# Casting and splitting four sums of weight blocks in one operation each

**Trace summary.** How to read it: one execution, slowest core, us unless ns; L and a number is a source line. 1 busy time by engine, 2 the same in 40 slices (tenths; PEclk the granted TensorE clock), 3 DMA queues, 4 the chain that set the end, 5 groups by cost and what they waited for, 6 DMA issues and landing times.

```text
span 1780.4 us, 21837 instructions
## 1 busy us (share of the span) xinstructions
PE 1750.2 (98%) x7826; PEld 1438.0 (81%) x7826; DVE 1352.1 (76%) x1332; ACT 945.9 (53%) x1029; POOL 71.3 (4%) x49
## 2 busy tenths in 40 slices
PE   8999999999999999999999999999999999999998
PEld 6777888787888888788888877888888888888886
DVE  7999999999964444655686568999999999854444
ACT  6655655555554344556654456565555555644442
POOL 5000000000000000100000016000000000000000
PEclk9999999999999999999999999999999999999999
DMA  6566665565585556665565656665656565666554
GB/s 229 201 201 198 193 202 196 193 206 188 172 288 191 181 177 221 190 210 169 165 198 167 208 159 234 193 209 189 205 194 200 195 197 192 211 222 213 198 184 149
DMA packets 136240, 351.14 MB, mean 197 GB/s; under 512 B 8172, under 2 KB 10356, under 8 KB 135284
## 3 DMA queue, kind: packets, MB, share of 16 engines
q1 hardware_dynamic: 136148, 350.32, 60.1%
q10 hardware_dynamic: 32, 0.01, 0.0%
HBM read 346.10 MB, written 4.19 MB: 197 GB/s over the span
## 4 chain that ended last, share of the span: by engine, by line
PE 77%; DVE 12%; issue 6%; POOL 2%; ACT 2%; DMA 1%; DVEq 0%; SPq 0%; ACTq 0%
PE ps L1211 15%; PE ps L1213 15%; PE ps L1212 15%; PE ps L1313 11%; PE ps L1315 10%; PE ps L1314 10%; DVE u_lo L927 4%; DVE t_lo L950 2%; DVE tsum L940 1%; DVE tsum L938 1%; POOL x L479 1%; DVE w_lo L821 1%; PE ps L1308 1%; ACT w_hi L526 1%; ACT t_hi L625 1%
## 5 line engine op out<-in xcount | busy, mean ns | idle before, releaser
L821 DVE TENSOR_TENSOR w_lo<-raw,w_hi 128x1024 fp32r<-128x1024 f32 x316 | 397.0, 1261 | 347.0 <-ACT w_hi L526 343.1
L526 ACT CAST w_hi<-raw 128x1024 fp32r<-128x1024 f32 x320 | 335.2, 1053 | 391.5 <-PE ps L1213 343.9
L927 DVE TENSOR_TENSOR u_lo<-u_raw,u_hi 128x1536 fp32r<-128x1536 f32 (+1 forms) x160 | 321.6, 2021 | 5.2 <-ACT u_hi L617 2.5
L1211 PE MATMUL ps<-w_hi,hT_hi 128*128 128x512 f32 x832 | 324.3, 390 | 0.8 <-DVE w_lo L821 0.8
L1213 PE MATMUL ps<-w_hi,hT_lo 128*128 128x512 f32 x832 | 323.8, 389 | 0.0
L1212 PE MATMUL ps<-w_lo,hT_hi 128*128 128x512 f32 x832 | 323.6, 389 | 0.0
L625 ACT CAST t_hi<-tsum 128x1024 fp32r<-128x1024 f32 x160 | 163.3, 1051 | 249.7 <-DVE tsum L940 133.0
L617 ACT CAST u_hi<-u_raw 128x1536 fp32r<-128x1536 f32 (+1 forms) x160 | 270.8, 1696 | 46.1 <-DMA u_raw<-in_ffn_w_up 23.9
L1313 PE MATMUL ps<-u_hi,xT_hi 128*128 128x512 f32 x640 | 251.4, 393 | 5.9 <-DVE u_lo L927 5.3
L1315 PE MATMUL ps<-u_hi,xT_lo 128*128 128x512 f32 x640 | 249.6, 390 | 0.0
L1314 PE MATMUL ps<-u_lo,xT_hi 128*128 128x512 f32 x640 | 249.4, 390 | 0.0
(11 more groups left out here) (141 smaller groups left out, 2011.5 us busy)
## 6 DMA issues: line engine op xcount, KB each, us to landing
raw<-in_ffn_w_down SPq DMA_DIRECT2D x176, 512.0 KB, 4.2
u_raw<-in_ffn_w_gate SPq DMA_DIRECT2D x80, 1024.0 KB, 5.0
u_raw<-in_ffn_w_up SPq DMA_DIRECT2D x80, 1024.0 KB, 5.0
raw<-in_w_in SPq DMA_DIRECT2D x80, 512.0 KB, 3.8
raw<-in_w_out SPq DMA_DIRECT2D x32, 512.0 KB, 4.1
raw<-in_ffn_w_gate SPq DMA_DIRECT2D x16, 512.0 KB, 4.9
raw<-in_ffn_w_up SPq DMA_DIRECT2D x16, 512.0 KB, 4.4
resid<-in_x SPq DMA_DIRECT2D x8, 256.0 KB, 8.0
```

Source lines behind the costliest of these rows:

```text
L526: sc.copy(w_hi[:, s], raw[:, s]).then_inc(hi_ready, 1)
L821: ve.tensor_tensor(w_lo[:, s], raw[:, s], w_hi[:, s].bitcast(f32), ALU.subtract).then_inc(lo_ready, 1)
L927: ve.tensor_tensor(unit(u_lo, p)[:, 0:n], unit(u_raw, p)[:, 0:n], unit(u_hi, p)[:, 0:n].bitcast(f32), ALU.subtract).then_inc(unit_lo, 1)
L1211: te.matmul(dst, xh, w_hi[:, s, k], start=start and k == 0, stop=False)
```

**Old kernel.**

- median of 3 runs: 1782.39 us (1781.9 to 1783.36)
- profiled execution: time, span: 1782.38 us, 1780.4 us
- TensorE busy (PE): 1750.2 us, 98%
- VectorE busy (DVE): 1352.1 us, 76%
- ScalarE busy (ACT): 945.9 us, 53%
- casts to t_hi (L625, ACT): 160 of 1051 ns
- subtractions to t_lo (L950, DVE): 160 of 1220 ns
- mean granted TensorE clock: 0.998

**Task.**

```
def swiglu(x, w_gate, w_up, w_down):
    return (jax.nn.silu(x @ w_gate) * (x @ w_up)) @ w_down

f = swiglu(rmsnorm(h, ffn1_pre_g[l]), ffn1_w_gate[l], ffn1_w_up[l], ffn1_w_down[l])
h = h + 0.5 * rmsnorm(f, ffn1_post_g[l])
...                                     # mixer
f = swiglu(rmsnorm(h, ffn2_pre_g[l]), ffn2_w_gate[l], ffn2_w_up[l], ffn2_w_down[l])
h = h + 0.5 * rmsnorm(f, ffn2_post_g[l])
```

**Modification.** The cast of the four sums and the subtraction are each one operation of 4 x 512 columns per partition, in place of two of 2 x 512. The first cast no longer starts when U1 and U2 are there, but when all four sums are; TensorE waits once for the whole t_lo, ahead of the first product with a sum, in place of once for each part. The order of the operations on every engine, and the buffers, stay.

```
             def sums_hi(f, q, p):
...
-                for h in range(2):
-                    act.wait_ge(sums_done, lin(q, 3 * NS, 3 * (NS * HALVES * f + n) + 2 + h))
-                    sc.copy(t_hi[:, 2 * h:2 * h + 2], tsum[:, (q[1] * NS + n) % 2, 2 * h:2 * h + 2]).then_inc(t_hi_done, 1)
+                act.wait_ge(sums_done, lin(q, 3 * NS, 3 * (NS * HALVES * f + n + 1)))
+                sc.copy(t_hi[:], tsum[:, (q[1] * NS + n) % 2]).then_inc(t_hi_done, 1)
...
             def sums_lo(f, q, p):
...
-                for h in range(2):
-                    dve.wait_ge(t_hi_done, lin(q, 2 * NS, 2 * (NS * HALVES * f + n) + h + 1))
-                    ve.tensor_tensor(t_lo[:, u, 2 * h:2 * h + 2], tsum[:, u, 2 * h:2 * h + 2],
-                                     t_hi[:, 2 * h:2 * h + 2].bitcast(f32), ALU.subtract).then_inc(t_lo_done, 1)
+                dve.wait_ge(t_hi_done, seven_count(f, q, n))
+                ve.tensor_tensor(t_lo[:, u], tsum[:, u], t_hi[:].bitcast(f32), ALU.subtract).then_inc(t_lo_done, 1)
...
                 three(bank(M3), form("S4"), *raw_of(B22), first, False)
-                pe.wait_ge(t_lo_done, lin(q, 2 * NS, 2 * (NS * HALVES * f + n) + 1))
+                pe.wait_ge(t_lo_done, seven_count(f, q, n))
...
-                pe.wait_ge(t_lo_done, lin(q, 2 * NS, 2 * (NS * HALVES * f + n) + 2))
                 if emptied:
                     pe.wait_ge(evac, lin(q, EVAC, done + 7))
                 three(bank(M4), a22, *sum_of(V4), first, False)
```

**Forecast.** TensorE and VectorE were taken as nearly tied, with the boundary of each half deciding: 18 x 0.83 = 15 us plus an estimated 1 to 2 us on the kernel before gave 1798 us, range 1790 to 1803.

**After the run.** Slower: a run takes 0.71% more time than it did.

The changed kernel takes 1795.99 us (median, 1795.08 to 1797.18) against 1782.88 us before: 13.1 us more, a ratio of 1.0071 with a 95% interval of 1.006 to 1.0083.

A forecast was written before the change was run, and what follows sets the result against it.

The forecast's parts named there:

- The step at the boundary: First seven-product unit of the next half: t_lo ends 0.83 us later, at 18 boundaries with bank sums behind it, 15 us.
- nothing is caught up: After each boundary: TensorE has no slack and the next cast again waits for TensorE, so the 0.83 us stays lost.
- VectorE's 20 waits for the cast: VectorE's idle time before t_lo: 24.1 us in 20 times, claimed to come once in each of the 20 halves.
- the five waits of up to 0.8 us for u_lo: TensorE's waits of 0.8 us for u_lo, claimed at five other boundaries of the first feed-forward, further down VectorE's queue.
- Off the path elsewhere: Away from the boundaries: VectorE's pure saving of 0.08 us per unit was claimed not to affect the time.
- The saving per unit: On VectorE, one subtraction in place of two: 2.36 - 2.28 = 0.08 us per unit.
- The extra 1 to 2 us: Estimated addition for the first unit of each feed-forward and the units behind a pair's hidden product: 1 to 2 us.
- The strongest way to the other side: Boundary has slack and VectorE, as the limit, gains 0.08 us in 80 units, 6 us, for 1776 us; faster: chance 0.04.

**Why the forecast of a loss was right, and what it had wrong.**

The main cause of the 13.1 us is the lost overlap at the boundary of the halves, in unit 0. There the cast waits until TensorE has ended unit 6 of the half before and so releases t_hi. With two casts VectorE starts the first subtraction when the first cast ends, 1.09 us behind that release (396.12 against 395.03); with one it starts 1.95 us behind it (401.88 against 399.93). The seven bank sums stand behind that subtraction in VectorE's queue, and TensorE needs them for its next unit 0. With only unit 0 put back the kernel took 1782.21 us, with only unit 0 changed 1796.95 us, against 1782.8 us before. With a second buffer for t_hi, so that the cast no longer waits for TensorE, the same change took 1773.23 us.

- The forecast was 1798 us, from 0.83 us at each of 18 boundaries, 15 us, and 1 to 2 us beside. Measured were 1796.0 us. The step at the boundary was right and a little large: from the start of the cast to the bank sums the time grew from 3.36 to 4.15 us, by 0.79. The forecast put 0.09 us between the end of the cast and the subtraction, and it was 0.04 (401.88 - 399.93 - 1.91). The statement that nothing is caught up doesn't hold for the even halves (counted from 0 in each feed-forward), which grew by only 0.65 us; the odd halves grew by 0.81 in the half shown and 0.82 on average.
- Two readings were off. Of VectorE's 20 waits for the cast, which the forecast put at the boundaries, 18 are there; the other two, of 1.1 and 1.2 us, lie ahead of unit 6 in the first half of each feed-forward. And the five waits of up to 0.8 us for u_lo before the change were put at boundaries: four of them are in the middle of the even halves, where TensorE starts unit 5, and the fifth is in the first half, at 65.75 us. The last of the four in the kernel before, from the timeline of TensorE:

```profile
427.48 0.50 PE L1313 MATMUL ps<-u_hi,xf 128*128 128x512 f32 x1 [0.82 <-DVE u_lo L927]
```

  The same start in the kernel after:

```profile
433.04 0.50 PE L1310 MATMUL ps<-u_hi,xf 128*128 128x512 f32 x1 [0.51 <-DVE u_lo L926]
```

  In an even half VectorE also makes the hidden product of the pair (1.28 us, twice), so from the boundary to unit 5 it sets the pace: 427.48 - 395.03 = 32.45 us before, 433.04 - 399.93 = 33.11 us after, +0.66. On that stretch the savings of units 2 and 4 count and take 0.13 of the 0.79 us back. "Off the path elsewhere", as the forecast had it of the saving, was wrong there.
- In the odd halves the single operations of units 2 and 4 make VectorE later, which the forecast put at nothing. There VectorE has no hidden product to make between the sums and t_lo, and the single cast starts only when all four sums are there. The subtraction of unit 2 started 1.67 us behind the u_lo ahead of it and now starts 1.95 us behind it, later by 0.28 us for a saving of 0.07. The rows of VectorE before and after:

```profile
366.28 1.76 DVE L927 TENSOR_TENSOR u_lo<-u_raw,u_hi 128x1536 fp32r<-128x1536 f32 x1
367.95 2.35 DVE L950 TENSOR_TENSOR t_lo<-tsum,t_hi 128x1024 fp32r<-128x1024 f32 x2
```

```profile
371.17 1.76 DVE L926 TENSOR_TENSOR u_lo<-u_raw,u_hi 128x1536 fp32r<-128x1536 f32 x1
373.12 2.29 DVE L948 TENSOR_TENSOR t_lo<-tsum,t_hi 128x2048 fp32r<-128x2048 f32 x1 [0.19 <-ACT t_hi L624]
```

  Part of it goes into a wait of 0.2 to 0.4 us for weights that VectorE had behind unit 4 in most odd halves of the first feed-forward and no longer has. So the +0.82 of the odd halves is not the boundary alone: with only unit 0 changed they grew by 0.69 us and the even ones by 0.78. Over both kinds, gain and cost nearly cancel: with the single operations in units 2, 4 and 6 alone the kernel took 1782.21 us against 1782.8, which can't be told from no change.
- The saving per unit was 0.08 us by the forecast. Operations queued behind one another overlap at their ends: from the start of t_lo to the start of the next operation the trace has 2.27 us for two subtractions (396.12 to 398.39) and 2.20 us for one (401.88 to 404.08), so 0.07 us. The Trainium skill, VectorE: DVE Perf Modes, section The TRN2 errata, says that a large tile pays the fixed cost once and many small ones each time, and gives (N + 151)/0.96 ns for an fp32 addition of two tensors. By that formula two of 1024 cost 157 ns more than one of 2048, an estimate. The rows agree with it in the single durations (1220 and 2291 ns), but show less than half of that difference between starts.
- The extra 1 to 2 us, put on the first unit of each feed-forward, which no longer gets half of its t_lo early, and on the units behind a pair's hidden product, were not there. In the first feed-forward the wait only changed its place: before, TensorE waited 0.65 us for u_lo at 65.75 us, after it 0.67 us for t_lo at 61.75 us; in the second it did not wait for t_lo. There the first half was 1.1 us longer in the profiled execution, but this is the clock: behind a wait of 3.5 us for u_lo, TensorE's matmuls started 0.43 us apart, at the lower of its two levels (1.2 GHz), up to the 7th of them before and up to the 13th after, and the granted clock of the 12 us from the first matmul was 0.87 before and 0.77 after. Whether the change has a part in that isn't shown. The halves with the hidden products are the even ones, which grew by less than the boundary's 0.79 us. With the cast whole and the subtraction in two, so that TensorE again has half of t_lo early, the kernel took 1799.8 us, slower still.
- The strongest way to the other side was slack at the boundary, with VectorE's saving as gain, 1776 us. Without slack on one buffer it didn't come. With a second buffer the kernel went below the one before by 9.6 us: the 0.8 us waits at unit 5 went as well. VectorE had stood still for 0.8 to 1.8 us at all boundaries but the first of each feed-forward (0.3 us), and now stands still for 0.2 us. How much of the 9.6 us is the buffer's alone, with two parts per operation, was not measured.

The Trainium skill, Perfetto Trace Analysis, section Optimization Strategy, says of consistent bubbles that the same gap repeating on the engine that should be saturated can mean that there is no room for the next tile (buffer count, tile sizes). This case agrees: TensorE's gap of 0.81 or 0.82 us returned every 85 us (172.50, 257.46, 342.52 and 427.48 us). It was 0.5 us with the change on one buffer, and it was gone with the change and a second buffer for t_hi.

**What to carry to other kernels.**

Two operations on a chain between engines are a pipeline: before they are merged, look whether the second engine waits for the first at any place, and what releases the first. Here 60 of 80 merged pairs changed nothing in sum that can be measured, and 20 behind a buffer's release cost 13 us, for a saving of 0.07 us each. Where the chain starts at the release of a buffer, look at the buffer first: a second one took 22.8 us off the changed kernel, more than the change of the operations had cost.

**What had not been expected.**

- TensorE's gap for u_lo shows up in the middle of the even halves, some 32 us behind the boundary wait that helps to cause it. The row names the operation that came last, u_lo; the idle time of VectorE that the second buffer took away lay at the boundary (0.90 us before t_lo at 396.12 us).
- A saving of 0.07 us per operation shows in the time where VectorE sets the pace: with the cast whole, two subtractions in place of one made the halves 0.21 us longer each, 3.8 us in all. That is three times 0.07 us, which fits the three units 0, 2 and 4 that VectorE prepares before TensorE's start of unit 5.
- A stop of TensorE cost more than the wait that its row names. The row has 0.21 us of idle time before the matmul that waited for a bank sum. But from start to start it is 0.60 us ahead of that matmul (405.55 to 406.15) and 0.34 us behind it (406.15 to 406.49), where matmuls in flow start 0.23 us apart: 0.48 us in all.
